# The chain of gate-score level operands moved from GpSimd to VectorE, dealt over VectorE's steps of a head

## The diff under test

The function `levels` moves from GpSimd's program to VectorE's. Its operations, their operands and the number of semaphore increments per head (42) are the same. It now takes a list of levels, and VectorE calls it once per step, right after the step's `lo` and ahead of the step's other work. GpSimd keeps only `last_outputs`.

```diff
+LEVELS = {4: (0, 1), 5: (2,), 6: (3,), 8: (4,), 9: (5,), 10: (6,), 12: (7,)}
+FIRST_LEVELS = {8: (0, 1), 9: (2, 3), 10: (4,), 12: (5, 6), 14: (7,)}
...
 # GpSimd
-            levels(0)
             with pool.Fori(1, H) as h:
                 last_outputs(h)
-                levels(h)
...
 # VectorE
+            def levels(h, parts):
+                def step(n, *products_of):
+                    for ins in products_of:
+                        ins.then_inc(products, 1)
+                    dve.wait_ge(products, h * steps + n)
+                for i in parts:
+                    if i == 0:
+                        step(3, tt(q_lev[0][:].rearrange("p (b s) -> p b s", s=1), halves(hquery[:, 0:NP], 1)[1],
+                                   halves(forget[:, 0:NP], 1)[1], ALU.mult),
+                             nc.vector.tensor_copy(run_f[:], forget[:, 0:NP]), nc.vector.memset(run_g[:], 1.0))
+                    if i == NLEV:
+                        n = 2 + 5 * NLEV
+                        step(n + 2, tt(q_lev[NLEV][:], hquery[:, P:NP], run_f[:, P:NP], ALU.mult),
+                             tt(k_top, hkey[:, 0:P], run_g[:, 0:P], ALU.mult))
+                        step(n + 3, tt(run_g[:, 0:P], run_g[:, 0:P], run_f[:, NP - 1:NP].broadcast_to([P, P]), ALU.mult))
+                        step(n + 5, tt(kbar[:, 0:P], hkey[:, 0:P], run_g[:, 0:P], ALU.mult),
+                             tt(kbar[:, P:NP][:, ::-1], hkey[:, P:NP], run_g[:, P:NP], ALU.mult))
+                        break
...
+                    if i:
+                        tt(q_lev[i][:].rearrange("p (b s) -> p b s", s=s), q1, f1, ALU.mult).then_inc(products, 1)
+                    tt(kl0, k0[:, 0:n], g0[:, 0:n], ALU.mult).then_inc(products, 1)
+                    step(3 + 5 * i + 2, tt(kl1, k0[:, n:], g0[:, n:], ALU.mult))
+                    step(3 + 5 * i + 3, tt(g0, g0, f1[:, :, s - 1:s].broadcast_to(shape), ALU.mult))
+                    step(3 + 5 * i + 4, tt(f1, f1, f0[:, :, s - 1:s].broadcast_to(shape), ALU.mult))
...
                     split_lo(4 + i, c + (4 + i), 1)
...
+                    levels(h, (FIRST_LEVELS if first else LEVELS).get(i, ()))
                     if not first:
                         tail(i, h)
```

More of the change, by code:

```diff
@@ L677, in _ @@
             nc.gpsimd.memset(hq_only[:], 0.0).then_inc(query_rows_clear, 1)
-            steps = 2 + 5 * NLEV + 5
             def last_outputs(h):
@@ L688, in last_outputs @@
                    ).then_inc(normed, 1)
[L690 to L730, removed]
@@ L831, in place_queries @@
                     q.rearrange("p (r g) -> p r g", r=2)).then_inc(queries_placed, 1)
+            steps = 2 + 5 * NLEV + 5
+            def levels(h, parts):
[16 more added lines that the diff above has]
+                        break
+                    s = 1 << i
+                    f0, f1 = halves(run_f[:], s)
+                    g0, g1 = halves(run_g[:], s)
+                    k0, _ = halves(hkey[:, 0:NP], s)
+                    _, q1 = halves(hquery[:, 0:NP], s)
+                    kl0, _ = halves(k_lev[i][:], s)
+                    kl1, _ = halves(k_lev[i][:, ::-1], s)
+                    n, shape = P // (2 * s), [P, NP // (2 * s), s]
+                    if i:
[4 more added lines that the diff above has]
+                    step(3 + 5 * i + 4, tt(f1, f1, f0[:, :, s - 1:s].broadcast_to(shape), ALU.mult))
             def masked_keys(out, rows):
```

## What the kernel has to compute

```python
z = to_heads(hf, HG_HEADS)
logf = jnp.logaddexp(jnp.log(lbh), jnp.log1p(-lbh) + jax.nn.log_sigmoid(z))   # f = lb + (1-lb) sigmoid(z)
k_in = (1.0 - lbh) * jax.nn.sigmoid(-z)
qh = jax.nn.silu(to_heads(hq, HG_HEADS))
# per chunk of tokens: A[n,m] = sum_d q[n,d] k[m,d] prod_{m<j<=n} f[j,d]  for m <= n
b = jnp.cumsum(lfc, axis=-2)
rel = jnp.where(causal, b[:, :, :, None, :] - b[:, :, None, :, :], -jnp.inf)
A = jnp.einsum('bhnd,bhmd,bhnmd->bhnm', qc, kc, jnp.exp(rel))
```

## Baseline

| of the profiled execution | value |
|---|---|
| its own time | 1773.85 us |
| span of the trace | 1772.1 us |
| TensorE matmul busy | 1749.3 us (99%) |
| VectorE busy | 1097.3 us (62%) |
| ScalarE busy | 756.7 us (43%) |
| GpSimd busy | 267.7 us (15%) |
| chain that ended last | PE 85%; DVE 5%; DMA 4%; issue 3%; ACT 2% |
| `L1151 PE MATMUL pA<-h_hi,hi`, idle before | 4.7 us, ended by DVE lo L754 (4.6) |
| `L1151 PE MATMUL pB<-h_hi,hi`, idle before | 5.1 us, ended by DVE lo L754 (5.1) |

### Its profile

One profiled execution on the slowest core, in us unless ns is written; L12 is line 12 of the kernel. 1 busy time (PEld: TensorE's weight loads), 2 busy tenths in 40 slices (PEclk: granted clock), 3 DMA queues, 4 the chain that ended last, 5 costly groups with the idle time before them and its releaser, 6 DMA issues.

```text
span 1772.1 us, 37773 instructions
## 1 busy us (share of the span) xinstructions
PE 1749.3 (99%) x14602; PEld 1733.1 (98%) x14602; DVE 1097.3 (62%) x1286; ACT 756.7 (43%) x891; POOL 267.7 (15%) x378
## 2 busy tenths in 40 slices
PE   9899999999999999999999999999999999999997
PEld 9899999999999999999999999999999999999997
DVE  7776776876767755555557755555555555555444
ACT  7354454543544644443434444444444344333332
POOL 0561642724616000000000000000000000000000
PEclk9999999999999999999999999999999999999999
DMA  9576675666666556565566566556556565565553
GB/s 296 179 224 186 194 209 178 199 200 182 213 192 198 179 179 187 174 186 183 181 207 206 169 190 188 178 180 182 181 180 189 179 185 180 182 187 179 184 185 109
DMA packets 390169, 334.11 MB, mean 189 GB/s; under 512 B 12640, under 2 KB 387680, under 8 KB 390112
## 3 DMA queue, kind: packets, MB, share of 16 engines
q1 hardware_dynamic: 369968, 318.58, 58.6%
q10 hardware_dynamic: 20144, 14.72, 2.7%
HBM read 316.93 MB, written 16.32 MB: 188 GB/s over the span
## 4 chain that ended last, share of the span: by engine, by line
PE 85%; DVE 5%; DMA 4%; issue 3%; ACT 2%; SPq 1%; ACTq 0%; DVEq 0%
PE pA L1151 13%; PE pA L1153 13%; PE pA L1152 13%; PE pB L1151 12%; PE pB L1153 12%; PE pB L1152 12%; DMA raw<-in_w_in 3%; PE p L1151 3%; PE p L1153 3%; PE p L1152 3%; DVE lo L754 1%; DMA out_hg_s<-S_hg 1%; DVE S_hg L995 1%; PE p L1269 1%; ACT hi L463 1%
## 5 line engine op out<-in xcount | busy, mean ns | idle before, releaser
L754 DVE TENSOR_TENSOR lo<-raw,hi 128x1024 fp32r<-128x1024 f32 x567 | 712.6, 1262 | 559.2 <-ACT hi L463 553.1
L463 ACT CAST hi<-raw 128x1024 fp32r<-128x1024 f32 x567 | 594.3, 1050 | 769.2 <-PE pA L1153 320.0
L1151 PE MATMUL pA<-h_hi,hi 128*128 128x264 f32 x1688 | 485.5, 288 | 4.7 <-DVE lo L754 4.6
L1153 PE MATMUL pA<-h_hi,lo 128*128 128x264 f32 x1688 | 477.9, 283 | 0.0
L1152 PE MATMUL pA<-h_lo,hi 128*128 128x264 f32 x1688 | 477.9, 283 | 0.0
L1151 PE MATMUL pB<-h_hi,hi 128*128 128x264 f32 x1472 | 420.5, 286 | 5.1 <-DVE lo L754 5.1
L1152 PE MATMUL pB<-h_lo,hi 128*128 128x264 f32 x1472 | 417.7, 284 | 0.0
L1153 PE MATMUL pB<-h_hi,lo 128*128 128x264 f32 x1472 | 417.7, 284 | 0.0
L1151 PEld LDWEIGHTS pA<-h_hi,hi 128*128 128x128 f32 x1688 | 317.4, 188 | 8.9 <-DVE lo L754 5.9
L1152 PEld LDWEIGHTS pA<-h_lo,hi 128*128 128x128 f32 x1688 | 317.5, 188 | 0.5
L1153 PEld LDWEIGHTS pA<-h_hi,lo 128*128 128x128 f32 x1688 | 317.3, 188 | 0.0
(11 more groups left out here) (265 smaller groups left out, 2386.1 us busy)
## 6 DMA issues: line engine op xcount, KB each, us to landing
raw<-in_w_fin SPq DMA_DIRECT2D x176, 512.0 KB, 3.5
raw<-in_w_in SPq DMA_DIRECT2D x128, 512.0 KB, 3.8
raw<-in_w_in SPq DMA_DIRECT2D x190, 256.0 KB, 3.8
raw<-in_w_fout SPq DMA_DIRECT2D x88, 512.0 KB, 4.2
raw<-in_w_ret SPq DMA_DIRECT2D x32, 512.0 KB, 4.4
raw<-in_w_out SPq DMA_DIRECT2D x32, 512.0 KB, 4.6
S_ret<-in_s_ret SPq DMA_DIRECT2D x32, 256.0 KB, 4.7
out_ret_s<-S_ret ACTq DMA_DIRECT2D x8, 1024.0 KB, 4.9
```

What stands on the lines that cost most here:

```text
L463: copy(hi[s], raw[s]).then_inc(hi_done, 1)
L754: tt(lo[s], raw[s], hi[s].bitcast(F32), ALU.subtract).then_inc(split_done, 1)
L1151: mm(outs[t][:, ::-1], w_hi, a_hi[:, kt, ::-1], start=(kt == 0), stop=False)
L1153: last = mm(outs[t][:, ::-1], w_lo, a_hi[:, kt, ::-1], start=False, stop=(kt == CK * n - 1))
```

## Measured

The edit cost 1.5% of the run time.

The changed kernel takes 1801.92 us (median of four runs, 1801.01 to 1802.47) against 1774.76 us of the kernel before in the same comparison: ratio 1.0154, 95% interval [1.0138, 1.0171], 27 us slower. That lies inside the range of the prediction and 4 us under its 1806 us. The profiled execution has a span of 1800.0 us.

A forecast was written before the change was run, and what follows sets the result against it. TensorE was taken to bound the heads, with VectorE's full stretch delaying it: seven heads losing about 4 us each (28 us) plus some 5 us in head 0 gave 1806 us, slower by 1.8%, range 1782 to 1824.

The forecast's parts named there:

- That TensorE bounds the heads, so GpSimd's free time is worth nothing: Heads: TensorE busy 79.03 of 80 us; work leaving GpSimd shortens nothing except through less contention and low-half waits.
- That VectorE's 62% of busy time hides a full stretch: VectorE, 59.70 of 80 us busy, runs almost without a gap from the gate projection (244.03) to the value parts (267.6 us).
- The cost of the chain: On VectorE: about 1.25 us a level, 9.5 us for levels 0 to 6, 11 us a head for the whole chain.
- The wait at the value parts and the waits for low halves: Value parts some 4.5 us late, partly as low-half waits at chunks 9 and 12, the rest before the value transposes.
- The size: Seven heads lose about 4 us each, 28 us, and head 0 some 5 us: 1806 us, slower by 1.8%.
- the contention: In each head VectorE gains an estimated 1.5 us from having fewer of GpSimd's memory accesses beside it.
- The 5 us for head 0: Head 0, where VectorE is behind already, loses some 5 us.
- The strongest rival, 1768 us,: VectorE's operations shrink more than counted, the ring absorbs the levels, TensorE's waits go: 1768 us; faster by over 0.2%: 0.07.
- the ring of four slots absorbs the levels: Part of the 1768 us rival: the ring of four takes up the levels placed among VectorE's low halves.
- TensorE loses its present waits: Part of the 1768 us rival: TensorE's waits for low halves, 1 us or less per head, disappear.

## Afterwards

### Why the prediction was right

**The main cause.** The change put 42 instructions, about 11 us, into each head of VectorE's program at the place where VectorE had almost no time left, between the projection for the gates and the value parts that TensorE needs behind chunk 13 of the head. TensorE waits there for the value parts, 1.84 us more in each of the seven later heads, and ahead of them for low halves, 1.25 us more on average. With the chain left out of the seven later heads the kernel took 1776.27 us instead of 1801.92 us; with the same 42 instructions dealt to VectorE's idle steps (its operands are then those of mixed heads) it took 1781.29 us. So four fifths of the cost is the place and not the amount, and moving GpSimd's work away gave almost nothing back.

**That TensorE bounds the heads, so GpSimd's free time is worth nothing.** Right. The kernel before with GpSimd's chain simply left out of seven heads took 1772.32 us against 1774.96 us, 2.6 us less (0.5 to 4 us by the interval). That was all the change could have won there. The prediction put the relief that VectorE gets when GpSimd's memory accesses are gone at 1.5 us of VectorE's time a head; it was 3.0 us in the head that was read.

**That VectorE's 62% of busy time hides a full stretch.** Right, and it carried the prediction. Over the whole heads VectorE was busy 59.7 of 80 us; in the 29.4 us of a head from chunk 4 to 13 it was busy 27.0 us. The idle time lay elsewhere: 97.7 us over the seven heads in waits for ScalarE's high halves, of which only 0.4 us in that head stood between the gate projection and the value parts. ScalarE in its turn waited 154 us over these heads for TensorE to free slots of the ring of four, so VectorE can't work ahead. The chain lengthened VectorE's way from the gate projection to the last value part from 23.55 to 29.2 us, by 5.7 us.

**The cost of the chain.** Predicted, from two other multiplications of VectorE: 0.28 and 0.21 us for 128 and 64 elements, 1.25 us for a level and 9.5 us for levels 0 to 6. Measured: 0.29 and 0.22 us, 1.33 us for a level, and 9.5 us for levels 0 to 6 (29.2 us after, less the 19.7 us of work in the same stretch without the chain).

**The wait at the value parts and the waits for low halves.** The prediction let part of the delay come as waits for low halves and the rest in front of the value transposes. Right in kind: 1.25 us a head ahead of the work behind chunk 13 and 1.84 us inside it. With levels 4 to 7 left out and levels 0 to 3 where the change put them, the kernel took 1786.97 us and only the waits for low halves remained. The chunks that it named were 9 and 12; TensorE waited at chunks 8 and 9, and at no chunk 12 of heads 1 to 7.

**The size.** Predicted 4 us for each of seven heads and 5 us for head 0, 1806 us; the traces have 3.5 and 3.4, 1802 us. The term that was off is the contention: VectorE's own work in the stretch shrank by 3.0 us when GpSimd's chain left (22.7 to 19.7 us), not by 1.5, and 0.9 us of short waits in the stretch were filled as well. So the stretch became 9.5 - 3.0 - 0.9 = 5.6 us longer. The value parts had been ready 2.9 us before TensorE came to them (267.6 against 270.5), which leaves 2.7 us, near the 1.25 + 1.84 us that TensorE lost on average. About 0.4 us more is lost behind, which the prediction left out: the masked keys of step 13 are late, for level 7 stands ahead of them. That the total came out so near is in part luck. The prediction's own terms, 267.6 + 9.5 - 1.5 us, give 275.6 us for the value parts, 5.1 us too late; it wrote 275 and 4.5, and then took 4 us a head without a reason for the difference. So it had too much at the value parts and nothing behind them. The 5 us for head 0 had no sum at all.

**The strongest rival, 1768 us,** was that VectorE's operations shrink more than counted without GpSimd's chain, that the ring of four slots absorbs the levels, and that TensorE loses its present waits. The first came true (3.0 us a head against 1.5), the rest didn't. By these durations the ring absorbs one level in a step (1.33 + 1.23 us against the 2.88 us of a chunk) but not two (3.2 + 1.2 us; TensorE waited 1.18 us at chunk 9, whose low half stands behind levels 0 and 1), and it doesn't help what is due at a certain chunk and isn't a low half.

**What stays open.** Whether some other dealing of the true chain comes near the kernel before was not found. The one that was tried, with levels 4 to 7 behind the value parts, took 1810.51 us, because the state update and the values' other parts then came late. A dealing with levels 0 and 1 in different steps wasn't tried. How much of the 2.6 us that GpSimd's chain cost before is real is open, too: two kernels without it in the seven heads have 70.06 and 70.38 us a head, the kernel before 70.39. Head 0's part is known only to about 1 us.

### What to carry to other kernels

Before moving a chain to an engine with free time, find the stretch between the chain's first input and its last consumer and read the busy share there: here it was 92% (27.0 of 29.4 us) where the mean was 75%. Add every other deadline in that stretch (here value parts, masked keys, state update), because each operation placed ahead of one delays it, once the slack in front of it is used up (2.9 us at the value parts). Idle time behind the stretch can't be spent in it.

### What the runs showed of the hardware

Beside GpSimd's work some operations of VectorE take several times as long, and a small one can lose more than a large one. While GpSimd gates the outputs of the head before, `hkey_back`, a scaling of 128 elements, takes 1330 ns; in head 0, where GpSimd is idle, 281 ns. The line of this operation in the kernel before (ns, min/median/max, first and last start):

```profile
L868 DVE TENSOR_SCALAR hkey_back<-z_nsig,omlb x8: 281/1330/1342, 42.6 to 530.1; 128x128 f32<-128x128 f32 x8
```

The copy of 8 queries took 0.62 us in the head of the kernel before that is shown, and 0.17 us in that of the kernel after; a low half took 2.01 us beside GpSimd's gating and 1.23 us without. It isn't all of them: `hkey`, a scaling of 264 elements, takes 344 to 351 ns in all eight heads; in the head shown it starts in a gap of 0.2 us between two of GpSimd's instructions. The Trainium skill, in "GPSIMD Engine Reference", section "Specifications", says that GpSimd shares its SBUF interfaces with VectorE, with contention for instructions with two SBUF inputs or in a two-port mode; the low half, which reads `raw` and `hi`, agrees with it. The scaling has one tensor as input, and no run shows which mode it ran in. What wasn't expected is how little of this reached TensorE: 3.0 us of VectorE's work in a head came back without GpSimd's chain, and by the medians about 0.4 us a head of the kernel's time.

Dependent instructions on VectorE that wait on a semaphore for each other start only about 0.04 us after the end of the one before (`run_g` at 267.42 for 0.29 us, `run_f` at 267.75), so a chain of small ones costs hardly more than the sum of its durations. Independent ones overlap: `k_lev` starts 0.21 us after the start of `q_lev`, which takes 0.28 us.
